# Layer 0's decode state update moved beside the first half's scan and attention stages, with its products on GpSimd

### What is the reference?

```python
def ssd_recurrent(xs, dt, a, bm, cm, h0):
    def step(h, inp):
        x_t, dt_t, b_t, c_t = inp
        h = h * jnp.exp(dt_t * a)[..., None, None] + jnp.einsum('bgrp,bgn->bgrpn', x_t * dt_t[..., None], b_t)
        return h, jnp.einsum('bgn,bgrpn->bgrp', c_t, h)
...
    y, h = scan_fn(xs, dt, a, bm, cm, h0)
    y = y + d_skip * xs
    y = y * jax.nn.silu(z)
    y = rms_norm(y, norm_g)
...
  x += W_out( sigmoid(g_a) * P_a(SSD(xn)) + sigmoid(g_b) * P_b(DSA(xn)) )
  x += PEER(RMSNorm(x))
```

### What was edited?

The state update of layer 0 leaves job S and becomes a job T of its own, begun before the first scan stage of the first half and ended after its second attention stage. Its buffers lie where the expert rings are. For each of the 16 pieces GpSimd makes four products or sums of 128 x 1024 (outer product, decay, sum, product with C), VectorE keeps the reduction; ScalarE copies the rows of B and C from PSUM, TensorE spreads them as before, and SyncE loads and stores the states through three buffers where there were four. Job S of layer 0 begins at unit 80, with weight 85 for mix where it had 165; from norm2 on its steps fall where they did. Layer 1 keeps its state update in S.

```diff
-    def __init__(self, programs, arg, end, weights, order):
+    def __init__(self, programs, arg, end, weights, order, base=0.0):
         self.programs, self.arg, self.end, self.weights = programs, arg, end, weights
         self.total = sum(weights.get(key, 0.0) for key in order)
-        self.cum, self.base, self.now, self.goal, self.rush = 0.0, 0.0, 0.0, 0.0, 1.0
+        self.cum, self.base, self.now, self.goal, self.rush = 0.0, base, base, base, 1.0
...
         def _(sp):
+            go = G.beside.by(sp, "SP") if "T" in G.beside.jobs else lambda part: None
             sp.dma_start(raw[:], G.tokm[t * P:(t + 1) * P, T_DT:T_DT + HS]).then_inc(sem("raw"), 16)
             sp.dma_start(S.z[:], G.tokm[t * P:(t + 1) * P, 0:DI]).then_inc(sem("z"), 16)
+            go(0.02)
             sp.wait_ge(sem("acs"), 2)
...
             for g in range(NG):
                 if g >= EBR:
+                    go(at(g - EBR + 0.2))
                     sp.wait_ge(sem("ydiag"), g - EBR + 1)
                 sp.dma_start(eb[:, g % EBR], G.decays[j, g * HPG:(g + 1) * HPG].rearrange("h l -> (h l)").partition_broadcast(P)
...
-    def __init__(self, nc, G, l, base):
-        self.G, self.l, self.sb = G, l, Region(nc, f"s{l}_", base)
+    def __init__(self, nc, G, l, base, early):
+        self.G, self.l, self.sb, self.early = G, l, Region(nc, f"s{l}_", base), early
...
+        sb = Region(nc, f"t{l}_", G.idle, IDLE_BYTES) if early else self.sb
+        self.ring = EARLY_RING if early else STATE_RING
+        self.raw, self.dsp, self.dt, self.ad = sb("raw", [n, HS]), sb("dsp", [n, 8, HS]), sb("dt", [n, HS]), sb("ad", [n, HS])
+        self.ea4, self.eaq = sb("ea4", [n, HS, P // HS]), sb("eaq", [P, n])
+        self.dt2, self.dsk2 = sb("dt2", [P, 2]), sb("dsk2", [P, 2])
+        self.xtf, self.xdt, self.ztf, self.ytf, self.junk = (sb(name, [P, P]) for name in ("xtf", "xdt", "ztf", "ytf", "junk"))
+        self.xdq, self.yq = sb("xdq", [P, n, CPP]), sb("yq", [P, n, CPP])
+        self.gss, self.grs = sb("gss", [P, 1]), sb("grs", [P, 1])
+        self.h, self.u = sb("h", [P, self.ring, CPP // 2, NST]), sb("u", [P, CPP, NST])
+        if early:
+            self.bc = sb("bc", [P, 2, 2 * P])
+            G.gates, self.gw = sb("gates", [P, 2, KD, 2 * P]), sb("gw", [P, 2, KD, P])
...
 def sample_sync(sp, J):
-    yield from sample_ssm_sync(sp, J)
+    if not J.early:
+        yield from sample_ssm_sync(sp, J)
     yield span(1)(0.0)
...
+def early_state_sync(sp, J):
+    G, sem, at, n = J.G, J.sem, span(0), DECB
+
+    def load(i):
+        r = i % J.ring
+        sp.dma_start(J.h[:, r].rearrange("p c n -> p (c n)"), state_half(G.state_ssm[J.l], i)).then_inc(sem(f"hin{r}"), 16)
+    sp.dma_start(J.raw[:], G.tokm[SEQ:TOK, T_DT:T_DT + HS]).then_inc(sem("raw"), 16)
+    sp.dma_start(J.ztf[:], G.tokm[SEQ:TOK, 0:DI]).then_inc(sem("z"), 16)
+    sp.dma_start(J.dsk2[:], G.dsk[0:n, :]).then_inc(sem("z"), 16)
+    for i in range(J.ring):
+        load(i)
+    yield at(0.08)
+    sp.wait_ge(sem("dtstep"), DT_DONE)
+    sp.dma_start(J.dt2[:], J.dt[:]).then_inc(sem("dt2"), 16)
+    yield at(0.14)
+    sp.wait_ge(sem("xdt"), 1)
+    for t in range(n):
+        sp.dma_start(J.xdq[:, t, :], J.xdt[CPP * t:CPP * (t + 1), :]).then_inc(sem("xdq"), 16)
+    for i in range(2 * n):
+        r = i % J.ring
+        yield at(0.2 + 0.65 * (i + 0.7) / (2 * n))
+        sp.wait_ge(sem("stepped"), i + 1)
+        sp.dma_start(state_half(G.ssm_sample[J.l], i), J.h[:, r].rearrange("p c n -> p (c n)")).then_inc(sem(f"hout{r}"), 16)
+        if i >= 1 and i - 1 + J.ring < 2 * n:
+            q = (i - 1) % J.ring
+            sp.wait_ge(sem("weighted"), i)
+            sp.wait_ge(sem(f"hout{q}"), 16 * ((i - 1) // J.ring + 1))
+            load(i - 1 + J.ring)
+    for b in range(n):
+        yield at(0.86)
+        sp.wait_ge(sem("reduced"), 2 * (b + 1))
+        sp.dma_start(J.ytf[CPP * b:CPP * (b + 1), :], J.yq[:, b, :]).then_inc(sem("yin"), 16)
+    for r in range(J.ring):
+        sp.wait_ge(sem(f"hout{r}"), 16 * ((2 * n - 1 - r) // J.ring + 1))
+    J.leave(sp)
+
+
...
+def early_state_tensor(pe, J):
+    G, sem, at, n = J.G, J.sem, span(0), DECB
+    b6 = G.bank[6]
+    pe.transpose(b6[:, 0:P], G.xcs[:].rearrange("p t f -> p (t f)"), G.ident[:]).then_inc(sem("xturned"), 1)
+    yield at(0.12)
+    pe.wait_ge(sem("ea"), 1)
+    pe.wait_ge(sem("sown"), 1)
+    pe.transpose(b6[:, 3 * P:3 * P + n], J.ea4[:].rearrange("p h r -> p (h r)"), G.ident[0:n, 0:n]).then_inc(sem("eaps"), 1)
+    for b in range(n):
+        yield at(0.15 + 0.65 * b / n)
+        if b:
+            pe.wait_ge(sem("bcopied"), b)
+        else:
+            pe.wait_ge(sem("eacopied"), 1)
+        for q in range(2):
+            for g in range(NG):
+                mm = pe.matmul(b6[g * 32:(g + 1) * 32, q * P:(q + 1) * P],
+                               G.bcs[:, b, q * NG + g:q * NG + g + 1].to_broadcast([P, 32]), G.ident[:], start=True, stop=True)
+        mm.then_inc(sem("bcast"), 1)
+    yield at(0.93)
+    pe.wait_ge(sem("normact"), 1)
+    pe.matmul(b6[:, 3 * P + 16:3 * P + 17], G.four[:], J.gss[:], start=True, stop=True).then_inc(sem("normpe"), 1)
+    yield at(0.97)
+    pe.wait_ge(sem("gated"), 3)
+    pe.transpose(b6[:, 2 * P:3 * P], J.ytf[:], G.ident[:]).then_inc(sem("normpe"), 1)
+    J.leave(pe)
+
...
+def early_state_scalar(act, J):
+    G, sem, at, n = J.G, J.sem, span(0), DECB
+    yield at(0.04)
+    dt_scalar(act, sem, J.dsp, n)
+    act.wait_ge(sem("dtstep"), DT_DONE)
+    act.activation(J.ea4[:], J.ad[:].unsqueeze(2).to_broadcast([n, HS, P // HS]), ACT.Exp).then_inc(sem("ea"), 1)
+    act.wait_ge(sem("z"), 32)
+    act.activation(J.ztf[:], J.ztf[:], ACT.Silu).then_inc(sem("zs"), 1)
+    for b in range(n):
+        yield at(0.17 + 0.65 * b / n)
+        act.wait_ge(sem("bcast"), b + 1)
+        if b >= 2:
+            act.wait_ge(sem("weighted"), 2 * (b - 1))
+        act.activation(J.bc[:, b % 2], G.bank[6][:, 0:2 * P], ACT.Copy).then_inc(sem("bcopied"), 1)
+    yield at(0.92)
+    act.wait_ge(sem("gated"), 1)
+    act.activation(J.junk[:], J.ytf[:], ACT.Square, accum_out=J.gss[:]).then_inc(sem("normact"), 1)
+    yield at(0.95)
+    act.wait_ge(sem("gated"), 2)
+    act.activation(J.grs[:], J.grs[:], ACT.Sqrt).then_inc(sem("normact"), 1)
+    J.leave(act)
+
...
+def early_state_pool(pool, J):
+    G, sem, at, n = J.G, J.sem, span(0), DECB
+    half = CPP // 2
+    own = Own(pool, sem("outer"))
+    for i in range(2 * n):
+        b, hf = divmod(i, 2)
+        c, r = slice(half * hf, half * (hf + 1)), i % J.ring
+        yield at(0.2 + 0.65 * (i + 0.3) / (2 * n))
+        if i == 0:
+            pool.wait_ge(sem("xdq"), 16 * n)
+            pool.wait_ge(sem("eacopied"), 1)
+        pool.wait_ge(sem("bcopied"), b + 1)
+        if b >= 1:
+            pool.wait_ge(sem("reduced"), i - 1)
+        row, u, h = J.bc[:, b % 2], J.u[:, c], J.h[:, r]
+        own(pool.tensor_tensor(u, row[:, 0:P].unsqueeze(1).to_broadcast([P, half, NST]),
+                               J.xdq[:, b, c].unsqueeze(2).to_broadcast([P, half, NST]), ALU.mult))
+        pool.wait_ge(sem(f"hin{r}"), 16 * (i // J.ring + 1))
+        own(pool.tensor_tensor(h, h, J.eaq[:, b:b + 1].unsqueeze(2).to_broadcast([P, half, NST]), ALU.mult))
+        pool.tensor_tensor(h, h, u, ALU.add).then_inc(sem("stepped"), 1)
+        pool.wait_ge(sem("stepped"), i + 1)
+        pool.tensor_tensor(u, h, row[:, P:2 * P].unsqueeze(1).to_broadcast([P, half, NST]), ALU.mult).then_inc(sem("weighted"), 1)
+    J.leave(pool)
...
+def early_state_vector(dve, J):
+    G, sem, at, n = J.G, J.sem, span(0), DECB
+    half = CPP // 2
+    yield at(0.04)
+    dve.wait_ge(sem("raw"), 16)
+    dt_vector(dve, sem, J.dsp, J.dt[:], J.ad[:], J.raw[:], G, n)
+    dve.wait_ge(sem("xturned"), 1)
+    own = Own(dve, sem("sown"))
+    own(dve.tensor_copy(J.xtf[:], G.bank[6][:, 0:P]))
+    yield at(0.12)
+    dve.wait_ge(sem("dt2"), 16)
+    dve.tensor_tensor(J.xdt[:].rearrange("p (a d) -> p a d", a=2), J.xtf[:].rearrange("p (a d) -> p a d", a=2),
+                      J.dt2[:].unsqueeze(2).to_broadcast([P, 2, HPD]), ALU.mult).then_inc(sem("xdt"), 1)
+    yield at(0.15)
+    dve.wait_ge(sem("eaps"), 1)
+    dve.tensor_copy(J.eaq[:], G.bank[6][:, 3 * P:3 * P + n]).then_inc(sem("eacopied"), 1)
+    for i in range(2 * n):
+        b, hf = divmod(i, 2)
+        c = slice(half * hf, half * (hf + 1))
+        yield at(0.2 + 0.65 * (i + 0.9) / (2 * n))
+        dve.wait_ge(sem("weighted"), i + 1)
+        dve.tensor_reduce(J.yq[:, b, c], J.u[:, c], AX.X, ALU.add).then_inc(sem("reduced"), 1)
...
+    dve.wait_ge(sem("zs"), 1)
+    x2 = J.xtf[:].rearrange("p (a d) -> p a d", a=2)
+    own(dve.tensor_tensor(x2, x2, J.dsk2[:].unsqueeze(2).to_broadcast([P, 2, HPD]), ALU.mult))
+    own(dve.tensor_tensor(J.ytf[:], J.ytf[:], J.xtf[:], ALU.add))
+    g = Own(dve, sem("gated"))
+    g(dve.tensor_tensor(J.ytf[:], J.ytf[:], J.ztf[:], ALU.mult))
...
```

(59 more changed lines are left out.)

### Where does the old version spend its time?

One profiled execution on the slowest core, in us unless ns is written; L12 is line 12 of the kernel. 1 busy time (PEld: TensorE's weight loads), 2 busy tenths in 40 slices (PEclk: granted clock), 3 DMA queues, 4 the chain that ended last, 5 costly groups with the idle time before them and its releaser, 6 DMA issues. The chain is left out here.

```text
span 5480.1 us, 52069 instructions
## 1 busy us (share of the span) xinstructions
PE 4210.1 (77%) x16732; PEld 2633.3 (48%) x16732; DVE 3537.7 (65%) x7830; ACT 1208.9 (22%) x3036; POOL 2485.3 (45%) x2215
## 2 busy tenths in 40 slices
PE   7956884676777988786777787878677898667777
PEld 6435774543443764353434575453343576223333
DVE  4064658776678546786767859876668654844544
ACT  2142220121432112210423221121232202111111
POOL 0000000356555544546555333456655554577776
PEclk9966995788888999898898898989888999888888
DMA  4312740688787977899889976689878897799999
GB/s 142 138 56 74 245 127 9 221 310 316 275 281 259 365 275 247 284 339 366 283 290 321 335 239 221 215 289 350 295 271 274 286 356 246 261 388 409 409 409 360
DMA packets 584871, 1484.80 MB, mean 271 GB/s; under 512 B 61096, under 2 KB 252680, under 8 KB 582184
## 3 DMA queue, kind: packets, MB, share of 16 engines
q0 software_dynamic: 307200, 1115.82, 56.5%
q1 hardware_dynamic: 261272, 331.39, 18.2%
q10 hardware_dynamic: 16128, 34.26, 1.6%
HBM read 1435.37 MB, written 45.93 MB: 270 GB/s over the span
## 5 line engine op out<-in xcount | busy, mean ns | idle before, releaser
L2769 PE MATMUL duo<-vring,diag 128*128 128x512 f32 (+1 forms) x2976 | 1516.4, 659 | 395.9 <-DMA vring<-in_peer_v,eidx 161.5
L2641 POOL DMA_INDIRECT uring<-in_peer_u,eidx x981 | 1147.3, 1170 | 1096.8 <-DVE uring L2677 638.4
L2722 POOL DMA_INDIRECT vring<-in_peer_v,eidx x1024 | 1136.5, 1110 | 1019.6 <-PE duo L2769 459.2
L2769 PEld LDWEIGHTS duo<-vring,diag 128*128 128x128 f32 (+1 forms) x2976 | 590.9, 208 | 1198.5 <-issue 957.2
L2677 DVE SCALAR_TENSOR_TENSOR uring<-uring,xr 128x1024 f32<-128x1024 f32 x795 | 959.2, 1221 | 194.7 <-DMA uring<-in_peer_u,eidx 170.1
L699 PE MATMUL duo<-wx,xT 128*128 128x512 f32 (+1 forms) x1152 | 498.0, 590 | 59.3 <-PEq L133 32.1
L2802 DVE SCALAR_TENSOR_TENSOR x_tok<-vring,wt,x_tok 128x1024 f32<-128x1024 f32 x296 | 386.6, 1306 | 97.4 <-DMA vring<-in_peer_v,eidx 72.3
L2750 ACT ACTIVATE diag<-ident,wt 128x128 f32<-128x128 f32 x728 | 269.6, 396 | 742.4 <-PE duo L2769 674.7
L2677 DVE SCALAR_TENSOR_TENSOR uring<-uring,duo 128x1024 f32<-128x1024 f32 x201 | 245.4, 1221 | 264.1 <-DMA uring<-in_peer_u,eidx 263.4
L533 PE MATMUL duo<-xT,wx 128*128 128x264 f32 (+1 forms) x1536 | 355.7, 395 | 36.5 <-ACT newcols L556 30.4
L699 PEld LDWEIGHTS duo<-wx,xT 128*128 128x128 f32 x1152 | 217.1, 201 | 317.1 <-issue 285.2
(11 more groups left out here) (473 smaller groups left out, 5308.9 us busy)
## 6 DMA issues: line engine op xcount, KB each, us to landing
wx<-in_w_in SPq DMA_DIRECT2D x32, 2048.0 KB
wx<-in_w_in SPq DMA_DIRECT2D x48, 1024.0 KB, 8.4
wm<-in_w_in SPq DMA_DIRECT2D x32, 1024.0 KB, 12.3
wm<-in_w_branch_a SPq DMA_DIRECT2D x32, 1024.0 KB, 11.3
wq<-in_peer_wq SPq DMA_DIRECT2D x32, 1024.0 KB, 7.4
tokm<-tout ACTq DMA_DIRECT2D x64, 256.0 KB
eb<-decays SPq DMA_DIRECT2D x32, 512.0 KB, 4.3
s_h<-in_state_ssm SPq DMA_DIRECT2D x32, 512.0 KB, 8.9
```

The lines of the kernel that those rows point to most:

```text
L2641: pool.indirect_dma_start(out=E.rings.urows[K % E.ur], out_offset=None, in_=table, in_offset=bass.IndirectOffsetOnAxis(ap=E.tiles[q][3][:, ...
L2722: pool.indirect_dma_start(out=E.rings.vrows[K % E.vr], out_offset=None, in_=table, in_offset=bass.IndirectOffsetOnAxis(ap=E.tiles[q][3][:, ...
L2769: mm = pe.matmul(G.bank[6 + c][0:m, :], G.diag[:, R % DR, 0:m], E.rings.vrows[K % E.vr][:, c * BANK:(c + 1) * BANK], start=first, stop=las ...
```

### How fast was the old version?

| | us |
|---|---|
| median of three runs | 5495.17 |
| lowest, highest | 5492.31, 5500.06 |
| profiled execution, its own time | 5481.82 |
| span of its trace | 5480.1 |

### What was predicted before the run?

TensorE was taken to pace layer 0's first mix. A gain of 32 us there against a cost of 48 us between the first scan and second attention made a net loss of 16 us: 5511 us, range 5462 to 5575 us.

### Did it help?

Run time went up by 0.74%.

With the change the kernel took 5531.87 us (median of 10 runs, 5523.8 to 5543.87), before it 5491.42 us (median of 10 runs, 5482.83 to 5508.27). The ratio is 1.0074, with a 95% interval of 1.0062 to 1.0087: 40 us slower. The profiled execution has a span of 5520.4 us where the one before had 5480.1, 40.3 us more.

The account below looks back on a forecast made before the run.

Parts of the forecast that it names:

- TensorE paces the first mix, and taking the state update out gives about 32 us: Layer 0's first mix: TensorE loses waits of 11.8 and 5.7, matmuls of 6.6, clock cost of 8; gain about 32 us.
- GpSimd takes about twice VectorE's time for a product, 155 us in all: First scan to second attention: 64 GpSimd products of 128x1024, bounded at 78 to 233 us, taken as 155 us.
- 155 us of work against 132 planned stretch the stages by 23 us, because engines stand in order behind GpSimd: Scan and attention stages: VectorE's reductions and ScalarE's copies stand in order behind GpSimd's products, costing 23 us.
- Half of the 19.5 us of reductions falls into idle time, and the job's small first steps land in the scan: Scan and attention stages: 16 reductions add 19.5 us to VectorE, costing 10 us; first steps are counted within another 15 us.
- VectorE's and GpSimd's products delay one another; with the first steps about 15 us: Scan and attention stages: VectorE's products on two on-chip operands and GpSimd's delay one another; with first steps, an estimated 15 us.
- Strongest way to the other side: GpSimd's products take at most 2 us each without hindering VectorE: only 15 us of cost remain, time 5478 us.

### Why the prediction had the side right and the size too small

The forecast was 5511 us, 16 us slower than before, in a range of 5462 to 5575 us. The change cost 40 us (5531.87 against 5491.42). That lies in the range because the range was wide; of the terms, the one that decides was put at about a quarter of what it costs.

The main cause, outright: the 64 products and sums that the change gives to GpSimd read their operands on chip, and many of VectorE's instructions with two operands on chip that meet one of them are held until it ends. With the same signals, and GpSimd held by fills of equal length, which write zeros into the same buffers and read nothing, the kernel took 5491.24 us in place of 5531.87, the time of the kernel before (ratio 0.9999); VectorE's busy time between the first scan and mix fell from 227.8 to 178.9 us. Put into the kernel before, where nobody waits for them, such products took it from 5491 to 5557.65 us (ratio 1.0126), fills of equal length only to 5504.2 (ratio 1.0020). What VectorE loses goes through to the time: with these idle products its busy time there rose by 66.0 us, and the stretch by 69.3.

The 78.1 us that the scan and attention stages lost split into three by kernels that leave parts out (stretches from the first scan to mix: 245.6 before, 263.7 with the products left out and GpSimd only passing on the signals, 282.5 with fills, 323.7 as changed): 18.1 us for the job's other work, 18.8 us for GpSimd's length, 41.2 us for its reads. The last holds both sides of the delay, VectorE's longer instructions and GpSimd's (155.5 us busy against 136.5 with fills); how they share it was not measured apart. Against the 78.1 us stand 37.5 us won in mix and the start of norm2.

Point by point:

- *TensorE paces the first mix, and taking the state update out gives about 32 us.* Right, and a little low: 37.5 us. In mix TensorE was busy 227.4 of 252 us and is now busy 212.3 of 213.6: its idle time fell by 23.3 us, of which the prediction counted 17.5 in two waits, its busy time by 15.1, where it counted 14.6. In the two kernels with idle GpSimd work, which keep the state update in mix, that part takes 259.7 and 263.5 us, in the three that move it 222.6 to 223.4.
- *GpSimd takes about twice VectorE's time for a product, 155 us in all.* The sum is met (155.5 us), but it is made up otherwise: 1.89 to 2.34 us for a product alone and up to 4.28 us beside VectorE's. That no such product was timed in the trace before was wrong: it has ten GpSimd products in its norm stages, 2.36 us each by the mean, and this row would have narrowed the price to 151 us for 64:

```profile
L475 POOL TENSOR_TENSOR sq<-xn,g2row 128x1024 f32<-128x1024 f32 (+1 forms) x10 | 23.5, 2356 | 54.2 <-ACT xn L420 46.9 <-DMA xn<-sq 7.2
```

- *155 us of work against 132 planned stretch the stages by 23 us, because engines stand in order behind GpSimd.* About right: 18.8 us between GpSimd only signalling and GpSimd held by fills. VectorE's reductions wait 13.3 us for GpSimd with the fills and not at all with the signals alone. Part of the rest is VectorE's tensor-with-scalar instructions, held by the fills' writes (169 to 415 ns).
- *Half of the 19.5 us of reductions falls into idle time, and the job's small first steps land in the scan.* Right in size: 10 us for the reductions and, by its best case below, some 5 for the first steps were forecast, 18.1 us was measured for reductions, first steps, copies, loads and stores together. The first steps show in the first tile, where ScalarE loads four more function tables of 1.28 us for them and VectorE's weighting starts at 281.07 us in place of 273.89.
- *VectorE's and GpSimd's products delay one another; with the first steps about 15 us.* This is the mis-sized term. The mutual delay alone costs 41.2 us; the prediction's best case, which drops the 23 us of stretch and the delay and keeps 15 of 48 us, shows that it put the delay at about 10. It was taken as a small addition, when an instruction of VectorE with two operands on chip can wait for most of a GpSimd product, a 128x32 one of 0.19 us as well as a large one: the 14 small steps of the second tile's scan went from 3.6 to 13.3 us, seven small score updates in the first attention from 2.68 to 8.39 us. The wait is paid per held instruction, so short ones that are held grow by the largest factor: one product of 128x32 became over six times as long by the mean (192 to 1200 ns), a 128x2048 sum 1.7 times (2292 to 3868 ns).
- *Strongest way to the other side: products of no more than 2 us that do not hinder VectorE, 5478 us.* The nearest to it is the kernel with fills in place of the products, 5491.24 us, though the nine fills of a piece take 8.57 us and four products of 2 us would take 8. With GpSimd's work gone altogether and only the signals passed on it is 5470.16 us. So without the delay by reads the change would have been worth nothing, and some 21 us only with GpSimd's work gone as well.

The Trainium skill, page "SBUF — State Buffer", section "Who interferes with whom", states that a VectorE instruction with two on-chip inputs contends with a GpSimd instruction that reads on chip and not with one that only writes, that copy and tensor_scalar contend with GpSimd when they run in a mode that uses both ports, that reductions do not, and of the mode that uses both ports that the engine that issues second is blocked for the whole instruction of the other. The traces here agree on each point that they touch: VectorE's score updates, with two on-chip inputs, went from 418 to 1629 ns beside products and took 418 beside fills; its tensor-with-scalar instructions went from 169 to 415 ns beside fills; its reductions took 553 ns without GpSimd's products and 553 beside them. In which mode the tensor-with-scalar instructions ran, no run here shows.

The page "GPSIMD Engine Reference" of the Trainium skill, section "Elementwise — side-by-side cycle accounting", gives 4497 ns against VectorE's 2293 for a sum of 2048 floats. Here 1024 took 2.34 us alone on GpSimd with two full operands, 1.9 times VectorE's 1.21, which agrees; the two forms that read one value along the inner axis took 1.89 us.

### What carries over to other kernels?

An idle GpSimd is not free next to a busy VectorE: before elementwise work is put there, look at what VectorE does in that stretch, and count its instructions with two on-chip operands, each of which may wait for most of a GpSimd instruction, however short it is itself. By these runs such work should be better placed beside stages in which VectorE idles, reduces or takes one operand from PSUM; that was not tried. And look up in the trace whether the engine does the operation anywhere already, since that row is the price.

### What did the runs show of the hardware that was not expected?

- VectorE's tensor-with-scalar instructions on 128x2 and 128x32 floats, with one tensor operand, were held by GpSimd's fills, which only write (169 to 415 ns, and one line from 181 to 578 ns); the score updates, with two operands on chip, were not (418 and 418 ns).
- The holding goes by whole instructions and both ways: a VectorE product of 0.19 us took 2.21 us and ended 0.05 us after GpSimd's, and a GpSimd product of 1.89 us took 3.82 us beside VectorE's 128x2048 sum and product, which themselves went from 2.29 to 3.87 us.
- On GpSimd a product in which one operand is the same along the inner axis took 1.89 us, one with two full rows 2.34 us, both of 128x1024 floats; a fill of that size took 0.95 us.
